# A strip phase with the last key's centre tap behind its barrier and the spectra loaded ahead of the gate rows

## The chip, the cores and the metric

The kernel runs on one Trainium2 chip, on 8 cores. Each core has five engines with instruction lists of their own: TensorE (PE, with its weight loads as PEld), VectorE (DVE), ScalarE (ACT), GpSimd (POOL) and SyncE (SP), which issues the transfers between device memory and the cores' on-chip memory. The metric is the device time in microseconds of the slowest core. Every core does the whole input projection, and from there on its own strip of the output, so that a core's end after the projection hangs on its own work.

## What is computed

One step of a diffusion backbone of one layer, for a prompt of 128 tokens and a sample of 1024 tokens on a grid 64 wide, model width 1024, all in float32. A layer is, cut to what matters:

```
h    = rmsnorm(x) * (1 + scale_m) + shift_m
proj = h @ w_in                       # columns: hyena (3 x 512) | mLSTM q, k, v, o (4 x 512) | 16 gates
u    = dwconv1d(hyena columns);  x0, x1, v = split(u);  v = v * x1
y_hy = (irfft(rfft(v) * rfft(kernel)) + bias * v) * x0
q, k = silu(dwconv1d(q and k columns));  k = k * HD ** -0.5
h_f, h_b = mlstm_scan forward and backward over chunks of 128 tokens, with gates i and f
y_ml = rmsnorm(h_f + h_b) * sigmoid(o)
x    = x + gate_m * (concat(y_hy, y_ml) @ w_out)
x    = x + gate_f * ffn(rmsnorm(x) ...)       # gated MLP with a 3x3 depthwise convolution
```

The 1-d convolution has three taps: `u[t-1] * w0 + u[t] * w1 + u[t+1] * w2 + b`. The mLSTM scan is also returned as a new state.

## The kernel before

The program is a row of phases. At the end of each phase (line 284) all engines wait for one another, and the next phase's lists begin. Two phases matter here.

**The projection phase** (`project_and_hyena`) goes through 18 items; an item is a block of 128 projected columns for all 1152 tokens, or three token tiles. TensorE makes the product of an item in PSUM. For a key block ACT then writes the centre tap with the bias into a staging buffer (line 1227), DVE adds the two other taps (lines 1477 and 1479), ACT takes the Silu (1234), POOL scales by `HD ** -0.5` (952), and SP stores the block to device memory (777, 778). Between the items run the forward transform, whose spectra are stored block by block (line 796), and the gates' recurrences. In the last items the core's strip of x is loaded, squared and summed; ACT takes the root (1179), DVE the reciprocal (1326), and POOL multiplies the strip's eight chunks by it (`scale_inputs`, line 441).

The last item, number 17, is the last key block. Before the change, its centre tap and four of the eight x scalings stand in the projection phase; the two other taps, Silu, scaling and store, and the other four x scalings, stand in the next phase. SP's last issue of the projection phase is the store of the last spectra (796).

**The strip phase** (`strip_tail`) works on the columns that a core owns. Its order is written out by hand, one list for each engine, with semaphores between them:

- TensorE turns the gates (lines 2496, 2497), makes back transforms 0 and 1 from the first half of the spectra (456, 458), with the selection of the gate rows (2532) between them; then the products of eight strip blocks, four of queries and four of the hyena gate x0 (2504), each over eight chunks of x. It waits for the second half of the spectra, makes back transforms 2 and 3, waits for the keys and for the taps of all eight blocks, turns the prompt's keys (2546), and goes on with scores (2575), start states (2585) and numerators (2558).
- ACT scales and shifts the eight chunks (2677), two instructions a chunk; between chunks 0 and 1 it copies the turned gate rows (2682), between chunks 3 and 4 it takes the last key's Silu (2685).
- DVE adds the last key's two taps (2759), copies the turned gate columns (2763), selects the gate rows (2778, 2780), clears the chunks' edges (2790), scales back transforms 0 and 1 (2770), and adds the taps of the four query blocks (2799). Then it waits for the gate rows of direction 1: decay arguments (2360, 2363), carried weights (2375, 2382). Behind these in its list stand the taps of the four x0 blocks (2799), the weighted queries (2389, 2391), and back transforms 2 and 3.
- POOL makes its four x scalings, scales the last key (2463), and does direction 0 of decay arguments, carried weights and queries when those gate rows are there.
- SP loads two weight units (2257) and, between them, stores the selected gate rows (2422); it stores the last key when it is scaled (2425, 2426); it waits for the stored rows and loads them back, broadcast to all partitions, one transfer of 1080 KB for each direction (2430); it waits for the last spectra's store and for back transform 1, and loads the second half of the spectra, 2048 KB, into the place of the first (433); then the start state, the keys, the values, and further weights.

All of these transfers go to one queue.

Of the kernel before, what the change touches and what calls it, by code (L numbers as in the profile page):

```python
# [19 lines left out]
ACT = mybir.ActivationFunctionType  # L20

P = 128
D = 1024
KD = D // P
# [5 lines left out]
CH = DH // P  # L30
# [36 lines left out]
PA = {}  # L67
# [325 lines left out]
SLOTS = 6  # L393
STRIP_PAD = 1024

PARITIES = ((1, (0, 1, 2, 7)), (0, (4, 3, 6, 5)))
# [40 lines left out]
def scale_inputs(nc, mem, chunks, done=None):  # L437

    strip = mem["strip"]
    for k in chunks:  # L440
        ins = nc.gpsimd.tensor_tensor(strip["squares"][:, k, :], strip["x_in"][:, k, :], strip["rstd"][:], ALU.mult)
        if done:
            ins.then_inc(done, 1)
# [18 lines left out]
def project_and_hyena(nc, io, mem, dram, x, rstd, h_hi, h_lo, stage, first_memory, last_kernel, spec_out, last_out, last_spectrum, strip_loads):  # L462
# [31 lines left out]
    with Phase(nc, "proj") as ph:  # L494
# [128 lines left out]
        def stage_of(n):  # L623
            return stage[:, place_of(n) % ST, :]
# [14 lines left out]
        def around(n):  # L639

            a = 3 * 512 * (n % 2) + P
            return flat[:, a - 1:a + WT + 1]
# [97 lines left out]
        def last_key(n):  # L740

            b = items[n][1] - NQ
            return dict(out=stage_of(n), src=around(n), head=items[n][1] % CH,
                        taps=[par[:, PA["ml_conv_w"] + 8 * t + b:PA["ml_conv_w"] + 8 * t + b + 1] for t in range(3)])
# [167 lines left out]
        def _(pool):  # L912
# [29 lines left out]
            for n in range(len(items)):  # L942
                u = items[n][2]
                if n == 9:
                    split_constants_lo(0)
                constants_between(n, 0)
                if n == len(items) - 1:
                    pool.wait_ge(x_inverted, 1)
                    scale_inputs(nc, mem, range(0, KD // 2))
                elif kind(n) == "k":  # L950
                    pool.wait_ge(silued, count(n, "k"))
                    nc.gpsimd.tensor_scalar(stage_of(n), stage_of(n), HD ** -0.5, 0.0, ALU.mult, ALU.add).then_inc(scaled, 1)
                if constants_first(n):
                    constants_between(n, 2)
                if n == last_item(u) and u + 2 < len(units) - 1:
                    split_unit_lo(u + 2)
                if not constants_first(n):
                    constants_between(n, 2)
# [156 lines left out]
        def _(act):  # L1115
# [71 lines left out]
            for n in range(len(items)):  # L1187
# [35 lines left out]
                else:  # L1223
                    w, bias = taps_of(n)
                    if k != "x1":
                        wait_stage_free(act, n)
                    nc.scalar.activation(target(n), product_at(n), ACT.Identity, scale=w[1], bias=bias).then_inc(center_done, 1)  # L1227
                    if n == 16:
# [928 lines left out]
def strip_tail(nc, io, mem, dram, last_out, last_spectrum, strip_loads):  # L2157
# [15 lines left out]
    with Phase(nc, "strip") as ph:  # L2173
# [42 lines left out]
        causal = cut["causal"].rearrange("p (k d t) -> p k d t", k=2, d=2)  # L2216
        key_tapped, key_conved, key_silued, key_scaled = (ph.sem(n) for n in ("key_tapped", "key_conv_done", "key_silu_done", "key_scaled"))
        raw_in = [ph.sem(f"weights_loaded{i}") for i in range(SLOTS)]
# [199 lines left out]
        def _(sp):  # L2418
# [6 lines left out]
            sp.dma_start(dram["k"][last_key["head"]][:, 0:LS], last_key["out"][:, 0:LS]).then_inc(last_out, 16)  # L2425
            sp.dma_start(dram["k"][last_key["head"]][:, LS:T], last_key["out"][:, PROMPT]).then_inc(last_out, 16)
            sp.wait_ge(rows_out, 32)
            for d in range(2):
                src = dram["scan_rows"][d:d + 1].rearrange("o r i t -> o (r i t)").broadcast_to([P, G * 3 * SG])
                sp.dma_start(rows[:, d].rearrange("p r i t -> p (r i t)"), src).then_inc(rows_in[d], 16)  # L2430

            sp.wait_ge(last_spectrum, 16)
            sp.wait_ge(back, 2)
            load_strip_spectrum(sp, mem, dram, 1, spectrum_in)

# [21 lines left out]
        def _(pool):  # L2457
            gtt = nc.gpsimd.tensor_tensor
            step = Chain(pool, pool_step)

            scale_inputs(nc, mem, range(KD // 2, KD), scaled)
            pool.wait_ge(key_silued, 1)
# [205 lines left out]
        def _(act):  # L2668
# [10 lines left out]

            shift(sq, mem["gain_mix"], 0, IN_PARTS, None, shifted, range(0, 1))  # L2680
            act.wait_ge(gates_turned, 1)
            A(rows_turned[:], ps[:, 1, 0:3 * P].rearrange("p (i t) -> p i t", t=P), ACT.Copy).then_inc(rows_copied, 1)
            shift(sq, mem["gain_mix"], 0, IN_PARTS, None, shifted, range(1, KD // 2))
            act.wait_ge(key_conved, 1)
            A(last_key["out"], last_key["out"], ACT.Silu).then_inc(key_silued, 1)
            act.wait_ge(scaled, KD // 2)
            shift(sq, mem["gain_mix"], 0, IN_PARTS, None, shifted, range(KD // 2, KD))

# [65 lines left out]
        def _(dve):  # L2754
            step = Chain(dve, dve_step)
            for t, sem in ((0, key_tapped), (2, key_conved)):
                if t:
                    dve.wait_ge(key_tapped, 1)
                stt(out=last_key["out"], in0=last_key["src"][:, t:t + WT], scalar=last_key["taps"][t], in1=last_key["out"],
                    op0=ALU.mult, op1=ALU.add).then_inc(sem, 1)  # L2760
            dve.wait_ge(gates_turned, 1)
            dve.wait_ge(tables_in, 16)
            nc.vector.tensor_copy(col[:], ps[:, 0, 0:3 * P].rearrange("p (i t) -> p i t", t=P)).then_inc(cols_copied, 1)
            def keep_back(c):
# [250 lines left out]
```

## Time and profile before

| | us |
|---|---|
| median of 2 runs | 679.28 (679.04 to 679.51) |
| the profiled execution | 679.21 |
| its span, core 6, the slowest | 677.3 |
| spans of cores 0 to 7 | 675.7, 670.1, 674.9, 674.8, 676.5, 676.6, 677.3, 670.4 |
| busy on core 6: PE, PEld | 623.5 (92%), 560.9 (83%) |
| busy on core 6: DVE, ACT, POOL | 393.6 (58%), 205.8 (30%), 156.4 (23%) |

The span is the time from a core's first instruction to its last; the profiled execution is longer than that by what lies around it. Each core's times count from its own start. A core's matmuls overlap and their ends are modelled, so that a busy TensorE can still run at half of its speed: the column PEclk of the stages gives the clock that was granted, 1.00 for 2.4 GHz, 0.50 for 1.2 GHz, and what lies between for a mixture. In the rows below, PEq, ACTq, SPq and so on are an engine's sequencer, "DRAIN" on line 284 is an engine coming to the end of its list in a phase, and "us to landing" counts from a transfer's issue.

### The profile page before, as it was taken

The numbers are of one execution on the slowest core, as the hardware profiler recorded it, in microseconds if no ns is written. First come the engines' busy times: TensorE is split into PE (matmuls) and PEld (weight loads), VectorE is DVE, ScalarE is ACT, GpSimd is POOL, SyncE is SP. The second block draws the span as 40 slices with busy tenths as digits, with TensorE's granted clock in tenths as the row PEclk, the third lists the DMA queues.
The fourth block names the chain that finished last, engine by engine and source line by source line (L and its number), as shares of the span: only waits on it lengthen the run. The fifth ranks groups of instructions, "written<-read, shape, count | busy, mean of one in ns | idle before, by whom it ended". The sixth has DMA issues, their size and how long they took to land. (4 is left out here: it accounts for less than half of the span.)

```text
span 677.3 us, 10106 instructions; the slowest of 8 cores (670.1 to 677.3 us)
## 1 busy us (share of the span) xinstructions
PE 623.5 (92%) x4071; PEld 560.9 (83%) x4071; DVE 393.6 (58%) x881; ACT 205.8 (30%) x335; POOL 156.4 (23%) x140
## 2 busy tenths in 40 slices
PE   4588897799999999999999897999999999999995
PEld 1244796677778989999998797999897999999995
DVE  3287747921112542498898734645955888888212
ACT  3355697411213222224212543010123322222001
POOL 2333298722020221230000406245000001101000
PEclk9989998999999999999999999599999999999999
DMA  5999261479870206445446898990335767675840
GB/s 133 312 336 333 74 218 63 171 251 324 275 234 1 63 0 203 148 148 170 95 100 212 273 277 276 317 308 17 124 105 194 232 197 236 195 236 181 250 138 35
DMA packets 74278, 126.25 MB, mean 186 GB/s; under 512 B 5133, under 2 KB 62197, under 8 KB 68599
## 3 DMA queue, kind: packets, MB, share of 16 engines
q1 hardware_dynamic: 73795, 125.56, 58.0%
q8 instruction: 32, 0.52, 0.3%
q14 instruction: 15, 0.12, 0.1%
q10 hardware_dynamic: 436, 0.04, 0.1%
HBM read 110.30 MB, written 15.29 MB: 185 GB/s over the span
## 5 line engine op out<-in xcount | busy, mean ns | idle before, releaser
L2504 PE MATMUL psum<-strip_squares,strip_weights 128*128 128x180 f32 (+1 forms) x896 | 142.4, 321 | 0.9 <-DVE strip_squares L2888 0.8
L2504 PEld LDWEIGHTS psum<-strip_squares,strip_weights 128*128 128x128 f32 x896 | 140.4, 190 | 2.6 <-issue 1.6
L260 PE MATMUL psum<-head_big_hi,w_hi 128*128 128x256 f32 (+3 forms) x386 | 102.4, 332 | 3.3 <-POOL head_big_lo L679 3.3
L2905 DVE SCALAR_TENSOR_TENSOR strip_conv_acc<-psum,par,strip_conv_acc 128x120 f32<-128x120 f32 (+1 forms) x352 | 92.3, 340 | 17.7 <-ACT strip_conv_acc L2734 17.7
L262 PE MATMUL psum<-head_big_lo,w_hi 128*128 128x256 f32 (+3 forms) x386 | 99.5, 325 | 0.0
L264 PE MATMUL psum<-head_big_hi,w_lo 128*128 128x256 f32 (+3 forms) x386 | 99.4, 325 | 0.0
L260 PEld LDWEIGHTS psum<-head_big_hi,w_hi 128*128 128x128 f32 x386 | 66.5, 189 | 15.8 <-issue 11.4
L264 PEld LDWEIGHTS psum<-head_big_hi,w_lo 128*128 128x128 f32 x386 | 66.4, 189 | 4.3
L262 PEld LDWEIGHTS psum<-head_big_lo,w_hi 128*128 128x128 f32 x386 | 66.4, 189 | 4.2
L915 POOL TENSOR_TENSOR w_lo<-w_raw,w_hi 128x2048 fp32r<-128x2048 f32 (+1 forms) x6 | 28.1, 4681 | 103.2 <-ACT w_hi L1121 103.2
L2734 ACT ACTIVATE strip_conv_acc<-psum,par 128x144 f32<-128x144 f32 x44 | 20.8, 472 | 81.8 <-PE psum L2504 81.7
L2489 POOL TENSOR_TENSOR strip_gated<-strip_conv_acc 128x144 f32<-128x144 f32 x22 | 10.3, 492 | 150.6 <-DVE strip_conv_acc L2905 150.6
L2504 PE MATMUL psum<-strip_gated,strip_weights 128*128 128x144 f32 x352 | 43.3, 286 | 0.0
L2504 PEld LDWEIGHTS psum<-strip_gated,strip_weights 128*128 128x128 f32 x352 | 43.2, 190 | 0.0
L260 PE MATMUL psum<-w_hi,head_big_hi 128*128 128x272 f32 (+1 forms) x144 | 41.3, 287 | 0.0
L264 PE MATMUL psum<-w_hi,head_big_lo 128*128 128x272 f32 (+1 forms) x144 | 41.0, 284 | 0.0
L262 PE MATMUL psum<-w_lo,head_big_hi 128*128 128x272 f32 (+1 forms) x144 | 40.9, 284 | 0.0
L1227 ACT ACTIVATE head_stage<-psum,par 128x1154 f32<-128x1154 f32 x8 | 10.5, 1314 | 58.4 <-PE psum L264 58.4
L260 PEld LDWEIGHTS psum<-w_hi,head_big_hi 128*128 128x128 f32 x144 | 27.2, 189 | 0.0
L262 PEld LDWEIGHTS psum<-w_lo,head_big_hi 128*128 128x128 f32 x144 | 27.1, 188 | 0.0
L264 PEld LDWEIGHTS psum<-w_hi,head_big_lo 128*128 128x128 f32 x144 | 27.1, 189 | 0.0
L1477 DVE SCALAR_TENSOR_TENSOR hyx_x<-psum,par,hyx_x 128x1154 f32<-128x1154 f32 x4 | 5.7, 1420 | 36.2 <-ACT hyx_x L1227 36.2
(338 smaller groups left out, 1027.3 us busy)
## 6 DMA issues: line engine op xcount, KB each, us to landing
strip_weights<-ffn_w_up SPq DMA_DIRECT2D x22, 1024.0 KB, 5.1
later_ada<-ada_w SPq DMA_DIRECT2D x16, 1024.0 KB, 8.4
filt_ada<-ada_w SPq DMA_DIRECT2D x8, 1024.0 KB, 14.8
w_raw<-w_in SPq DMA_DIRECT2D x8, 1024.0 KB, 7.0
strip_weights<-ffn_w_down SPq DMA_DIRECT2D x8, 1024.0 KB, 5.8
strip_weights<-w_in SPq DMA_DIRECT2D x6, 1024.0 KB, 13.8
rownorm_x<-x_sample SPq DMA_DIRECT2D x8, 512.0 KB, 8.5
scratch_kt<-kt_spec SPq DMA_DIRECT2D x4, 1024.0 KB, 4.1
```

The lines of the kernel that those rows point to most:

```text
L260: ins = nc.tensor.matmul(out, wh, x_hi(k, i), start=begin, stop=False)
L262: ins = nc.tensor.matmul(out, wh, x_lo(k, i), start=False, stop=False)
L264: ins = nc.tensor.matmul(out, wl, x_hi(k, i), start=False, stop=end)
L915: nc.gpsimd.tensor_tensor(weight_part("lo", u), raw(u), weight_part("hi", u).bitcast(F32), ALU.subtract)\
L1227: nc.scalar.activation(target(n), product_at(n), ACT.Identity, scale=w[1], bias=bias).then_inc(center_done, 1)
L1477: stt(out=out, in0=src[:, 0:WT], scalar=w[0], in1=out, op0=ALU.mult, op1=ALU.add).then_inc(tap_done, 1)
L2489: gtt(g[:, n, :], acc[:, (4 * i + 2 + j) % 8, :], acc[:, (4 * i + j) % 8, :], ALU.mult).then_inc(gated, 1)
L2504: ins = nc.tensor.matmul(out, weight_block(u, k, j), x_of(k), start=first and k == 0, stop=last and k == n - 1)
L2734: A(own_grid(acc[:, n % 8, :]), strip_grid(up_bank(n))[:, :, 1:1 + OWN_W], ACT.Identity, scale=tap_weight(i, loc, 4), bias=ffn_bias(i, loc ...
L2905: ins = stt(out=out, in0=strip_grid(up_bank(n))[:, r0 + dy:r1 + dy, 1 + dx:1 + dx + OWN_W], scalar=tap_weight(i, loc, t), in1=out, op0=ALU ...
```

## The change

The centre tap of the last key (item 17) is no longer written in the projection phase. ACT writes it as its first instruction of the strip phase, and DVE waits for it ahead of the two other taps; DVE's copy of the turned gate columns now stands ahead of these taps. Of the eight x scalings on POOL two instead of four stand in the projection phase, and six in the strip phase; ACT shifts chunks 0 and 1, then chunks 2 to 5 as they are scaled, takes the last key's Silu, and shifts chunks 6 and 7. On SP the load of the second half of the spectra, with its two waits, stands ahead of the loads of the gate rows, with theirs.

```diff
+SCALED_BEFORE = 2
...
-                    scale_inputs(nc, mem, range(0, KD // 2))
+                    scale_inputs(nc, mem, range(0, SCALED_BEFORE))
...
-                    nc.scalar.activation(target(n), product_at(n), ACT.Identity, scale=w[1], bias=bias).then_inc(center_done, 1)
+                    if n < len(items) - 1:
+                        nc.scalar.activation(target(n), product_at(n), ACT.Identity, scale=w[1], bias=bias).then_inc(center_done, 1)
...
+            sp.wait_ge(last_spectrum, 16)
+            sp.wait_ge(back, 2)
+            load_strip_spectrum(sp, mem, dram, 1, spectrum_in)
             sp.wait_ge(rows_out, 32)
             for d in range(2):
                 src = dram["scan_rows"][d:d + 1].rearrange("o r i t -> o (r i t)").broadcast_to([P, G * 3 * SG])
                 sp.dma_start(rows[:, d].rearrange("p r i t -> p (r i t)"), src).then_inc(rows_in[d], 16)
-
-            sp.wait_ge(last_spectrum, 16)
-            sp.wait_ge(back, 2)
-            load_strip_spectrum(sp, mem, dram, 1, spectrum_in)
...
-            scale_inputs(nc, mem, range(KD // 2, KD), scaled)
+            scale_inputs(nc, mem, range(SCALED_BEFORE, KD), scaled)
...
-            shift(sq, mem["gain_mix"], 0, IN_PARTS, None, shifted, range(0, 1))
+            A(last_key["out"], last_key["src"][:, 1:1 + WT], ACT.Identity, scale=last_key["taps"][1], bias=last_key["bias"]).then_inc(key_centered, 1)
             act.wait_ge(gates_turned, 1)
             A(rows_turned[:], ps[:, 1, 0:3 * P].rearrange("p (i t) -> p i t", t=P), ACT.Copy).then_inc(rows_copied, 1)
-            shift(sq, mem["gain_mix"], 0, IN_PARTS, None, shifted, range(1, KD // 2))
+            shift(sq, mem["gain_mix"], 0, IN_PARTS, None, shifted, range(SCALED_BEFORE))
+            for k in range(SCALED_BEFORE, 6):
+                act.wait_ge(scaled, k + 1 - SCALED_BEFORE)
+                shift(sq, mem["gain_mix"], 0, IN_PARTS, None, shifted, range(k, k + 1))
             act.wait_ge(key_conved, 1)
             A(last_key["out"], last_key["out"], ACT.Silu).then_inc(key_silued, 1)
-            act.wait_ge(scaled, KD // 2)
-            shift(sq, mem["gain_mix"], 0, IN_PARTS, None, shifted, range(KD // 2, KD))
+            act.wait_ge(scaled, KD - SCALED_BEFORE)
+            shift(sq, mem["gain_mix"], 0, IN_PARTS, None, shifted, range(6, KD))
...
+            dve.wait_ge(gates_turned, 1)
+            nc.vector.tensor_copy(col[:], ps[:, 0, 0:3 * P].rearrange("p (i t) -> p i t", t=P)).then_inc(cols_copied, 1)
+            dve.wait_ge(key_centered, 1)
             for t, sem in ((0, key_tapped), (2, key_conved)):
...
-            dve.wait_ge(gates_turned, 1)
             dve.wait_ge(tables_in, 16)
-            nc.vector.tensor_copy(col[:], ps[:, 0, 0:3 * P].rearrange("p (i t) -> p i t", t=P)).then_inc(cols_copied, 1)
```

## Rows read from the trace of the kernel before

**Rows 1.** Spans of two cores, with the mean granted clock of TensorE.
```profile
core 5: 676.6 us, clock 0.973
core 6: 677.3 us, clock 0.978
```
**Rows 2.** Chain of waits, core 6: start us, length us, what.
```profile
402.71 20.88 DMA strip_spectrum<-scratch_ys
...
439.19 0.93 PE psum L2546 x4
```
**Rows 3.** Time line of TensorE, core 6: start us, length us, instructions [idle before, releaser].
```profile
385.70 0.74 PE L2496 MATMUL psum<-ident,front_gates 128*128 128x128 f32 x5 [3.11 <-PEq L284]
...
395.13 23.61 PE L2504 MATMUL psum<-strip_squares,strip_weights 128*128 128x216 f32 x128
423.63 7.12 PE L456 MATMUL psum<-strip_consts,strip_spectrum 128*128 128x80 f32 x32 [4.90 <-DMA strip_spectrum<-scratch_ys]
```
**Rows 4.** Stages of core 6: length, busy us, granted clock, DMA share, GB/s.
```profile
386.00:404.00 18.00, 18.00 (x134) 18.00 (x132) 8.63 (x31) 9.61 (x21) 3.65 (x5) 1.00 1.00 293
418.00:424.00 6.00, 1.10 (x7) 0.77 (x5) 5.83 (x13) 3.28 (x4) 5.50 (x7) 0.82 0.99 347
424.00:436.00 12.00, 12.00 (x58) 12.00 (x58) 9.68 (x17) 0.00 (x0) 3.09 (x2) 0.50 1.00 334
439.00:444.00 5.00, 5.00 (x23) 4.63 (x24) 2.27 (x11) 1.88 (x2) 2.33 (x4) 0.67 0.99 254
```
**Rows 5.** Chain of waits, core 5.
```profile
406.13 25.93 PE psum L2504 x128
432.05 3.53 PE psum L456 x32
...
440.00 0.48 PE psum L2546 x4
```
**Rows 6.** Waits of core 5, 384 to 445: total us, times, longest.
```profile
PE psum L2496 <- PEq L284: 3.5, 1, 3.5
```
**Rows 7.** Two stages of core 5.
```profile
386.00:404.00 18.00, 14.82 (x76) 14.85 (x77) 5.59 (x24) 10.01 (x20) 4.91 (x8) 0.63 0.92 256
404.00:418.00 14.00, 14.00 (x63) 13.70 (x63) 2.27 (x7) 1.51 (x3) 1.47 (x1) 0.75 0.80 240
```
**Rows 8.** Time line of ACT, core 6, around the phase change.
```profile
382.63 1.31 ACT L1227 ACTIVATE head_stage<-psum,par 128x1154 f32<-128x1154 f32 x1 [1.00 <-PE psum L264]
...
391.77 3.04 ACT L2677 ACTIVATE strip_squares<-strip_squares,mod,gain_mix 128x192 f32<-128x192 f32 x8
```
**Rows 9.** Time line of POOL, core 6, around the phase change.
```profile
380.93 3.29 POOL L441 TENSOR_TENSOR strip_squares<-strip_x_in,strip_rstd 128x216 f32<-128x216 f32 x4 [1.24 <-DVE strip_rstd L1326]
...
391.95 1.20 POOL L2463 TENSOR_SCALAR head_stage<-head_stage 128x1154 f32<-128x1154 f32 x1 [3.33 <-ACT head_stage L2685]
```
**Rows 10.** Line 284, core 6, 376 to 390: ns min/median/max, first and last start.
```profile
L284 PEldq DRAIN  x1: 3350/3350/3350, 379.3 to 379.3; - x1
L284 POOLq DRAIN  x1: 3374/3374/3374, 380.9 to 380.9; - x1
...
L284 SPq DRAIN  x1: 7/7/7, 385.4 to 385.4; - x1
```
**Rows 11.** Time line of SP's queue, core 5.
```profile
385.42 3.20 SPq L796 DMA_DIRECT2D scratch_ys<-hyf_v_spectrum  x1
...
402.58 1.31 SPq L2430 DMA_DIRECT2D strip_rows<-scratch_scan_rows  x2
406.20 0.37 SPq L433 DMA_DIRECT2D strip_spectrum<-scratch_ys  x1
```
**Rows 12.** Time line of DVE, core 6.
```profile
416.25 1.08 DVE L2360 TENSOR_TENSOR strip_decay<-strip_rows,strip_consts 128x640 f32<-128x640 f32 x2 [7.77 <-DMA strip_rows<-scratch_scan_rows]
...
428.74 3.10 DVE L2799 SCALAR_TENSOR_TENSOR strip_x<-psum,par,strip_x 128x180 f32<-128x180 f32 x8
```
**Rows 13.** Transfers of core 5: KB each, median us to landing.
```profile
strip_spectrum<-scratch_ys SPq DMA_DIRECT2D x1, 2048.0 KB, 21.4
```

More of the change, by code:

```diff
@@ L742, in last_key @@
             b = items[n][1] - NQ
-            return dict(out=stage_of(n), src=around(n), head=items[n][1] % CH,
+            return dict(out=stage_of(n), src=around(n), head=items[n][1] % CH, bias=par[:, PA["ml_conv_b"] + b:PA["ml_conv_b"] + b + 1],
                         taps=[par[:, PA["ml_conv_w"] + 8 * t + b:PA["ml_conv_w"] + 8 * t + b + 1] for t in range(3)])
@@ L2216, in strip_tail @@
         causal = cut["causal"].rearrange("p (k d t) -> p k d t", k=2, d=2)
-        key_tapped, key_conved, key_silued, key_scaled = (ph.sem(n) for n in ("key_tapped", "key_conv_done", "key_silu_done", "key_scaled"))
+        key_centered, key_tapped, key_conved, key_silued, key_scaled = (ph.sem(n) for n in ("key_centered", "key_tapped", "key_conv_done", "key_silu_done", "key_scaled"))
         raw_in = [ph.sem(f"weights_loaded{i}") for i in range(SLOTS)]
```

## The prediction

> **What bounds the kernel now.** First the spans: no core waits for another in the part that changes, so the slowest core's own end counts; core 6 ends at 677.3 us and core 5 at 676.6 [rows 1]. The profiled execution took 679.21 us, so 1.9 us lie around core 6's span; it stands 0.07 us under the median of 679.28.
>
> Then the chain of waits of core 6. From the phase change on it is TensorE's, except for one stretch: the load of the spectra's second half is issued at 402.71, lands 20.88 us later, at 423.59, and only at 439.19 does TensorE turn the keys [rows 2]. The time line says the same from TensorE's side: the eight strip products run from 395.13 for 23.61 us, to 418.74, then TensorE sits idle for 4.90 us [rows 3]. The third view is the granted clock by stage: 1.00 before that wait, 0.82 in the stage that holds it, 0.50 from 424 to 436, 0.67 from 439 to 444 [rows 4]. With the two levels of 2.4 and 1.2 GHz, 0.82 of 6 us means half clock from 421.8, and 0.67 of 5 us means until 442.3. So the two back transforms, 423.63 to 439.19, ran wholly at half clock: 7.8 us each.
>
> Core 5 shows another pattern. It has no idle before these transforms; they take 432.05 to 440.00 together, 7.95 us, and the keys are turned then [rows 5]. It lost its time earlier: TensorE waited 3.5 us at the phase change [rows 6], and the clock of the next two stages is 0.63 and 0.75 [rows 7], half clock until 411.0. From the turned keys to the end the two cores need 677.3 − 439.19 = 238.1 and 676.6 − 440.00 = 236.6 us; the difference is the 3.1 us that core 6 still had at half clock (439.2 to 442.3), which cost half of themselves. So **end = time of the turned keys + 236.6 + half of the slow time behind it**, and the question is when the keys are turned.
>
> **The change, part by part.**
>
> *The phase change.* Out go one tap of 1.31 us on ACT [rows 8] and two of four scalings on POOL, 3.29/4 = 0.82 us each, 1.64 us [rows 9]. On core 6 TensorE's list is done at 379.3 + 3.35 = 382.65, POOL's at 384.3, and SP's at 385.4; TensorE resumes at 385.70 [rows 3, 10]. SP is last, with a store whose issue took 3.20 us on core 5 (385.42 to 388.62) [rows 11]; nothing of it moves. Bounds: a gain of 2.75 us (385.4 − 382.65) if SP's issue became short, no loss. I take 0, since SP's list ahead of the phase change is the same. So the idle of 3.1 and 3.5 us stays, and core 5 still loses its clock there.
>
> *Behind the phase change.* ACT gets 1.31 us more ahead of its last two shifts, so they end at about 396.1 instead of 391.77 + 3.04 = 394.81 [rows 8]. The first strip product needs the eighth chunk only in its last eighth: 395.13 + 7/8 × 23.61/8 = 397.7. Cover: the two back transforms ahead of 395.13. Without it the 1.3 us would stand on the path. POOL's six scalings take at most 6 × 0.82 = 4.9 us, and ACT's shifts, 0.76 us a chunk, follow them. The last key's Silu is behind the tap and two more chunks (2 × 3.04/4 = 1.5), so its scaling on POOL ends at 391.95 + 1.20 + 2.8 = 396.0 [rows 9]. SP waits there for the key's stores; it then waits for the second back transform (395.1) and issues the spectra at about 397 to 398 instead of 402.71. DVE's copy now precedes the two key taps; they end some 1.5 us later, under the same cover. I cost all this at 0.
>
> *The spectra.* The queue serves transfers in the order of issue, and behind the spectra now come the two gate-row loads. The spectra, 2.0 MB, take the slot of the rows, 2.1 MB, which had landed by 416.25, when DVE's wait for them ended [rows 12]; that is before 418.74. The idle of 4.90 us goes, and with it the slow transforms: the pair takes core 5's 7.95 us, and TensorE is through at 418.74 + 7.95 = 426.7, 12.5 us earlier.
>
> *What is late next.* The rows land where the spectra landed, at 423.59. DVE starts its decay arguments and its half of the carried weights with them, and the taps of the hyena gate's four blocks stand behind these in its list: 416.25 to 428.74 + 3.10 = 431.84, 15.6 us [rows 12]. TensorE waits for these taps before it turns the keys: 423.59 + 15.6 = **439.2**. That is where it stood before: the 12.5 us become idle time. The idle is longer than the one that lowered the clock, so the keys are turned at half clock. How long? On core 6 the clock was back 3.1 us after the denser products began (439.2 to 442.3), on core 5 4.9 us after (strip products from 406.13, 411.0). That is 1.6 to 2.5 us of cost, against 1.6 before. Core 6 ends at 677.3 to 678.2.
>
> *Core 5.* SP is to wait for the second back transform ahead of the gate rows, and here, at half clock, that wait ends late: the spectra go out at 406.20 as before, the rows behind them instead of at 402.58 [rows 11]. The spectra's load landed 21.4 us after its issue, with the rows ahead of it [rows 13]; the rows now land there, at 427.6, if the queue doesn't run dry (0 to 4.0 us more; I take 0, since the DMA share of that stage is 0.80, near full). Plus 15.6 gives 443.2 for the turned keys: **3.2 us later** than 440.00, idle that wasn't there. End: 676.6 + 3.2 = 679.8. Whether 3.2 us of idle lowers the clock is open: 3.11 us on core 6 did not (1.00 behind it), 3.5 us here did [rows 3, 4, 6, 7]. If it does, 1.6 to 2.5 us come on top: 681.4 to 682.3. I take 680.6, between the two.
>
> **Sum:** core 5 becomes the slowest, 680.6 + 1.9 = **682.5 us**, 3.2 us (0.5%) slower. Own range of this case: 681.7 (no fall) to 688.2 (682.3 + 4.0 + 1.9).
>
> **Rivals.** A measurement here tells 2% (13.6 us) from no change.
>
> *Slower: the low clock lasts.* On core 6 it stayed low for 18.7 us after TensorE resumed (423.63 to 442.3), with TensorE busy all the time [rows 4]. If the scores and numerators from the turned keys on start into the same, they lose 9.3 us: core 5 ends at 679.8 + 9.3 = 689.1, 691.0 us; with the queue run dry as well, 695. It decides if TensorE's idle lowers the clock and the scores don't raise it. For it: 18.7 us; against it: both returns within 5 us of the denser products. The Trainium skill, TensorE: Matmul & The Clock Gate, section "What's actually happening", says that throttled is the default and that activity lifts it. By that rule the scores, which are activity, would bring the clock back early and the sum stays at 682.5; the trace agrees for the products, but not for the back transforms, which were busy at 0.50 for 12 us. Chance 0.15.
>
> *Quicker: the rows aren't pushed back whole.* The DMA share while the rows were served is 0.80 on core 5 [rows 7]; if rows and spectra fill each other's gaps, 0.2 × 14 = 2.8 us come back, core 5 turns its keys at 440.4 and core 6 at 436.4: 677.0 + 1.9 = 678.9 us. Less than 676.6 + 1.9 = 678.5 needs core 5's own path to shrink, which never waited for the spectra; that takes a shorter SP issue too, so that the clock doesn't fall at the phase change (up to 2.75 us: 675.8). Chance 0.2.
>
> *It doesn't do what it says:* the key's scaling comes so late that the spectra go out hardly earlier, TensorE still waits and the clock still falls there: core 6 as before, core 5 at 676.6 to 679.8, 679.2 to 681.7 us. Against it: 5 us between 397 and 402.71. Chance 0.07.
>
> **Numbers.** Forecast 0.58, the rivals 0.15, 0.2 and 0.07. Time 682.5. Leaving out the tail above 689.5 (most of the slow rival) and below 676.5, under 2 in 10, the range is 676.5 to 689.5. Faster by over 2% (under 665.7) needs waits to go that I can't name: 0.02. Slower by over 2% (over 692.9) is the slow rival with the queue run dry, or the clock low for longer: 0.06. Within: 0.92.
>
> **What would show it.** In the profile after: SP still last at the phase change; no wait for spectra ahead of the third back transform; DVE's wait for the gate rows 7 us longer on core 6; TensorE idle some 12 us ahead of the turned keys on core 6 and 3 us on core 5, released by DVE's taps; a clock of 0.50 in some 3 to 5 us behind. Wrong would be: rows landing before 420 on core 6, a phase change without idle, or half clock for more than 8 us behind the turned keys.

## The result, and the profile after

The changed kernel took 684.9 us (median of 12 runs) against 679.86 us for the kernel before (median of the runs made beside it). The ratio is **1.006, with a 95% interval of 1.0042 to 1.0078**: slower by 5.0 us between the medians and by some 4 us by the ratio, which compares means, and "no difference" by the 2% measure. In some executions, whatever the kernel, the cores of a die get a lower clock and take some per cent longer (756.93 us in one of the eleven runs of the kernel before); the ratios, and the medians given for the experiments, leave such runs out. The prediction said 682.5 us and 0.5% slower. The profiled execution took 685.81 us; its slowest core is core 2.

Spans and mean granted clock of the changed kernel; the last two answer to [rows 1]. The slowest core is another one.

```profile
core 2: 683.9 us, clock 0.963
...
core 5: 682.8 us, clock 0.966
core 6: 679.2 us, clock 0.965
```

TensorE's time line of core 2 of the changed kernel (start us, length us, instructions, idle before and what released it), for [rows 3]:

```profile
389.70 1.30 PE L2497 MATMUL psum<-ident,front_gates 128*128 128x128 f32 x5 [3.84 <-PEq L284]
...
391.22 6.95 PE L457 MATMUL psum<-strip_consts,strip_spectrum 128*128 128x80 f32 x32
...
407.71 25.69 PE L2505 MATMUL psum<-strip_squares,strip_weights 128*128 128x216 f32 x128
433.24 3.69 PE L457 MATMUL psum<-strip_consts,strip_spectrum 128*128 128x80 f32 x32
...
445.15 1.09 PE L2547 MATMUL psum<-ident,strip_keys 128*128 128x128 f32 x4 [3.80 <-DVE strip_x L2804]
...
452.49 2.34 PE L2586 MATMUL psum<-strip_rows,front_gates 128*128 128x160 f32 x16
```

The wait for spectra of 4.90 us that core 6 had in [rows 3] is gone: the third back transform (433.24) follows the strip products at once. In its place stands an idle of 3.80 us ahead of the turned keys, released by DVE's taps. The chain of waits of core 2 runs through the gate rows and DVE, where [rows 2] ran through the spectra:

```profile
408.88 20.57 DMA strip_rows<-scratch_scan_rows
...
441.12 0.75 DVE strip_rows L2384
...
445.15 1.09 PE psum L2547 x4
```

DVE's time line of core 2, for [rows 12]: from the landed rows (429.47) to the last tap (441.90 + 3.10 = 445.00) it is 15.5 us, as before (15.6).

```profile
429.47 1.16 DVE L2362 TENSOR_TENSOR strip_decay<-strip_rows,strip_consts 128x640 f32<-128x640 f32 x2 [6.33 <-DMA strip_rows<-scratch_scan_rows]
...
441.90 3.10 DVE L2804 SCALAR_TENSOR_TENSOR strip_x<-psum,par,strip_x 128x180 f32<-128x180 f32 x8
```

SP's queue of core 2, for [rows 11]. The store is again the last thing ahead of the phase change, and the rows now go out behind the spectra:

```profile
385.61 3.52 SPq L797 DMA_DIRECT2D scratch_ys<-hyf_v_spectrum  x1
...
407.96 0.37 SPq L434 DMA_DIRECT2D strip_spectrum<-scratch_ys  x1
408.37 0.96 SPq L2435 DMA_DIRECT2D strip_rows<-scratch_scan_rows  x2
```

Stretches of TensorE on core 2 (length, busy us, granted clock, DMA share, GB/s), for [rows 4, 7]. The clock is at half in the first stretch, back in full, and at half again around the turned keys. The second fall is new for a core of this kind: core 5 before had none.

```profile
391.00:407.00 16.00, 16.00 (x77) 0.50 0.72 234
433.00:442.00 9.00, 8.35 (x75) 1.00 1.01 344
442.00:449.00 7.00, 3.85 (x16) 0.55 1.00 270
```

**One row holds the whole effect.** Behind the first of the start-state products (line 2586, line 2585 before) nothing differs. On core 2 it is 683.9 − 452.49 = 231.4 us to the end. Cores 6 and 5 of the kernel before, whose rows follow (same view), have 677.3 − 445.83 = 231.5 and 676.6 − 445.07 = 231.5 us, and the other cores of both profiles agree with these within 0.1 us:

```profile
445.83 2.34 PE L2585 MATMUL psum<-strip_rows,front_gates 128*128 128x160 f32 x16
```

```profile
445.07 2.34 PE L2585 MATMUL psum<-strip_rows,front_gates 128*128 128x160 f32 x16
```

The slowest core starts them 452.49 − 445.83 = 6.7 us later, and its span is 6.6 us longer. 4.0 us of that already stand at the turned gates (389.70 against 385.70), on which more is said below the table. So the experiments below are read by this start, and by its distance from the turned gates (line 2497, the first product behind the phase change).

### The profile page after: what moved, and what is told of

The parts are those of the page before. It is cut to its first block and busy times, and to the rows that moved or that the text cites. A ratio compares the mean times of both kernels' runs of the same rounds, so it can differ in the third digit from the quotient of the medians.

```text
span 683.9 us, 10107 instructions; the slowest of 8 cores (674.6 to 683.9 us)
## 1 busy us (share of the span) xinstructions
PE 636.0 (93%) x4071; PEld 568.9 (83%) x4071; DVE 391.4 (57%) x881; ACT 206.0 (30%) x335; POOL 157.6 (23%) x140
## 5 line engine op out<-in xcount | busy, mean ns | idle before, releaser
L2505 PE MATMUL psum<-strip_squares,strip_weights 128*128 128x180 f32 (+1 forms) x896 | 144.5, 324 | 0.9 <-DVE strip_squares L2893 0.8
L2505 PEld LDWEIGHTS psum<-strip_squares,strip_weights 128*128 128x128 f32 x896 | 142.2, 192 | 2.9 <-issue 1.6
L2490 POOL TENSOR_TENSOR strip_gated<-strip_conv_acc 128x144 f32<-128x144 f32 x22 | 10.3, 492 | 150.6 <-DVE strip_conv_acc L2910 150.6
```

The source lines that it names most:

```text
L2490: gtt(g[:, n, :], acc[:, (4 * i + 2 + j) % 8, :], acc[:, (4 * i + j) % 8, :], ALU.mult).then_inc(gated, 1)
L2505: ins = nc.tensor.matmul(out, weight_block(u, k, j), x_of(k), start=first and k == 0, stop=last and k == n - 1)
```

## Experiments

Theory 1: the order of the loads is the whole loss. The rows land later, DVE's 15.5 us begin with them, the keys and all behind them wait, and the clock falls in that wait. Theory 2: the work moved behind the barrier costs as well. The first two rows are the executions of the section above. The other runs stood on three chips, so each is compared with the kernel before on its own chip. The last two columns are means over the cores of one profiled execution, in us: when the gates are turned, and how long it is from there to the start-state products.

| kernel | ratio to before, 95% interval | gates turned | gates to start states |
|---|---|---|---|
| before | 1 | 385.5 | 57.5 |
| changed | 1.006, 1.0042 to 1.0078 | 387.6 | 61.1 |
| order alone (first chip) | 1.0035, 0.9996 to 1.0074 | 396.7 | 58.1 |
| barrier part alone (first chip) | 1.0013, 0.9968 to 1.0058 | 396.5 | 53.6 |
| rows first (first chip) | 1.0025, 0.9985 to 1.0065 | 396.7 | 52.2 |
| both weight loads late (first chip) | 1.0055, 1.0024 to 1.0086 | 394.1 | 60.7 |
| changed, again (second chip) | 1.0061, 1.0038 to 1.0085 | 386.9 | 60.6 |
| products ahead of the keys (second) | 1.0051, 1.0033 to 1.0069 | 386.5 | 60.4 |
| taps first (second) | 0.9983, 0.9969 to 0.9996 | 387.4 | 54.2 |
| rows first, one load late (second) | 1.005, 1.0033 to 1.0068 | 384.7 | 62.0 |
| order alone, again (third) | 1.0079, 1.0056 to 1.0102 | 387.2 | 60.3 |
| one load late (third) | 1.0047, 1.0029 to 1.0066 | 383.8 | 62.4 |
| one load late, taps first (third) | 0.9969, 0.9951 to 0.9986 | 383.9 | 57.1 |
| before, same two edits (third) | 1.0044, 1.0019 to 1.0068 | 387.2 | 57.1 |

The gates are turned 2.1 us later on the mean in the changed kernel than in the kernel before, and no run ties that to the change: on the first chip the order alone and the barrier part alone turn them at 396.7 and 396.5, and the order alone again (387.2) is as late as the changed kernel again (386.9).

Off the first chip one can also see on how many cores the clock is at half behind the phase change: there the strip products begin 16.6 to 18.0 us behind the gates, on the others 9.4 to 11.1. It is four cores before, seven in the changed kernel, five in each of the two "again" rows, six with the products ahead of the keys, four with the taps first, seven in the last row, and none with one load late on the changed kernel. That number is not the loss. Over the cores at half clock alone, the last column is 56.6 us before, 61.3 and 61.5 in the two profiles of the changed kernel, 61.3 with the order alone, 56.8 with the taps first and 56.6 in the last row.

**Which half of the change costs?** Order alone: the kernel before with the change's lines in SP's list.

```diff
+            sp.wait_ge(last_spectrum, 16)
+            sp.wait_ge(back, 2)
+            load_strip_spectrum(sp, mem, dram, 1, spectrum_in)
             sp.wait_ge(rows_out, 32)
             ...   (the two row loads)
-            sp.wait_ge(last_spectrum, 16)
-            sp.wait_ge(back, 2)
-            load_strip_spectrum(sp, mem, dram, 1, spectrum_in)
```

> Only the order of the loads is changed: the spectra's second half ahead of the gate rows, the phase change as in the kernel before. Theory 1 (the order is the whole loss: the rows land some 4 us later on the slow cores, VectorE's chain of 15.5 us starts with them, the keys are turned 3 to 5 us later and the clock falls a second time): 684 to 685.5 us, 1.005 to 1.009 of the time before, and cores with two stretches of half clock in the trace. Theory 2 (the loss comes from the work moved behind the barrier): within 1.5 us of the time before, 679 to 681 us.

The barrier part alone is the rest of the change, with SP's list as before.

> Only the work behind the barrier is changed: centre tap and six scalings behind it, the rows loaded ahead of the spectra as before. Theory 1 (the order is the whole loss): 678.5 to 681 us, 0.998 to 1.002 of the time before, the strip products start no later after the barrier. Theory 2 (the work moved behind the barrier, and with it more cores whose clock falls at the phase change): 683 to 685.5 us.

Both stood on a chip on which the kernel before takes 716.8 us, and both intervals hold 1: the times tell nothing. The traces do: from the turned gates to the start states it is 58.1 us with the order alone and 53.6 with the barrier part alone. TensorE waits 8.31 us for DVE's taps on the slowest core of the first (453.26); in the second no core waits more than 1.31 us ahead of the keys. So the order alone was run again, on a chip where before takes 681.6 us:

> Once more only the order of the loads changed, beside the three that follow. Theory 1 (the order is the whole loss): 1.004 to 1.008 of the time before, TensorE idle ahead of the keys and released by VectorE's taps. Theory 2 (the work behind the barrier is at least half of the loss): 0.999 to 1.003.

Measured: 686.1 us, 1.0079 (1.0056 to 1.0102). TensorE on its slowest core, core 5, shows the changed kernel's pattern:

```profile
389.10 1.30 PE L2496 MATMUL psum<-ident,front_gates 128*128 128x128 f32 x5 [4.39 <-PEq L284]
...
444.10 1.09 PE L2546 MATMUL psum<-ident,strip_keys 128*128 128x128 f32 x4 [3.50 <-DVE strip_x L2799]
```

The changed kernel itself was measured again on the second chip:

> The changed kernel itself, beside the three that follow. Theory 1 (the rows behind the spectra are the whole loss): from the turned gates to the turned keys it needs 52 to 55 us, TensorE idle for 2 to 9 us ahead of the keys and released there by VectorE's taps, on every core; time 1.004 to 1.009 of the kernel before. Theory 2 (the work behind the barrier counts too): that stretch is longer than in the run with the order alone (46.8 to 54.2 us) by over 2 us.

It gave 1.0061 (1.0038 to 1.0085): the same as the order alone within the intervals, and its stretch of 60.6 us equals the 60.3 of the order alone. Theory 2 falls: the order alone costs as much as the whole change, and the barrier part costs nothing that these runs can see. By itself the barrier part was timed only on the first chip.

**Is it the rows, through DVE's list?** In the changed kernel the taps are moved ahead of the decay arguments:

```diff
-            for b in range(CH):
+            for b in range(2 * CH):
                 strip_conv(b)
             decay_arguments(nc.vector, 1)
             carried_weights(nc.vector, 1, step)
-            for b in range(CH, 2 * CH):
-                strip_conv(b)
```

> The changed kernel with VectorE's order changed: the taps of the hyena gate's four blocks stand ahead of the decay arguments and the carried weights. If the keys' turn itself is what the chain holds up: keys turned 3 to 9 us earlier, when the back transforms end, and the time falls by up to 5 us. If what follows needs the carried weights anyway (theory 1: the rows bound the stage whatever stands behind them): the keys are turned earlier, the same idle comes back at the scores or at the normaliser's products, and the time stays within 1.5 us of the changed kernel.

Measured: 679.75 us, 0.9983 (0.9969 to 0.9996), 5.5 us less than the changed kernel on the same chip and faster than the kernel before. On its slowest core, core 1, where the gates were turned as late as 391.55, TensorE runs on:

```profile
391.55 0.88 PE L2497 MATMUL psum<-ident,front_gates 128*128 128x128 f32 x5 [4.80 <-PEq L284]
...
442.19 0.63 PE L2547 MATMUL psum<-ident,strip_keys 128*128 128x128 f32 x4
...
448.05 2.41 PE L2586 MATMUL psum<-strip_rows,front_gates 128*128 128x160 f32 x16 [0.48 <-issue]
```

This is the experiment that shows the cause, and in it my expectation for theory 1 fell ("the same idle comes back at the scores"). The keys, two chunks of scores and the filling products, 442.19 to 447.57 here, need the taps but not the carried weights. With the taps in front they run beside DVE's work on the rows; with the taps behind it they run after it. The rows' lateness cost as much as it did because independent work stood behind it in DVE's list.

A rival remains: the taps in front might be a gain in any order of the loads, and the kernel before was not run with this edit alone. Its traces speak against it: in the profile before no core waits for the taps ahead of the keys, and with both edits of the last row the cores at half clock need 56.6 us, as without them.

**What is the second fall of the clock worth?** Five products were put into the idle ahead of the keys:

```diff
+            pe.wait_ge(hy_kept, 2)
+            pe.wait_ge(conved, CH)
+            keep_busy(6, 2)
+            for b in range(CH + 1, 2 * CH):
+                pe.wait_ge(conved, b)
+                keep_busy(6, 1)
             pe.wait_ge(conved, 2 * CH)
```

> The changed kernel with five extra products on TensorE in its idle time ahead of the turned keys (two when the back transforms are done, one behind each of three blocks of the taps; their result is not used). Theory 1a (the second fall of the clock is part of the loss): keys turned at the same time, no half clock behind them, 2 to 4 us less than the changed kernel. Theory 1b (only the lateness of the rows counts): the fall is gone or not, and the time stays within 1 us of the changed kernel, or 0.5 to 1 us more for the products themselves.

Measured: 1.0051 (1.0033 to 1.0069), which can't be told from the changed kernel's 1.0061. On core 2, half clock after the phase change as there, the clock stays full:

```profile
436.00:452.00 16.00, 16.00 (x94) 1.00 1.00 294
```

From the turned keys to the start states it needs 450.57 − 445.38 = 5.2 us, against 452.49 − 445.15 = 7.3 on core 2 of the changed kernel and 8.15 on its core 5 (443.14 to 451.29). So the fall costs 2 to 3 us, but the products end late, and the keys are turned later by about as much: 55.2 us behind the gates on the mean of the cores, 53.3 in the changed kernel beside it. Expectation 1a held for the clock and not for the time.

**Is the fall at the phase change the cause?** The last store ahead of it takes SP 1.6 to 4.2 us in the changed kernel. First both weight loads in front of it were moved behind the barrier (`strip_in` as their semaphore in both):

```diff
-                    for i in range(2):
-                        sp.dma_start(*unit_place(mem, io, i)).then_inc(strip_in, 16)
...
+            for u in range(2):
+                sp.dma_start(*unit_place(mem, io, u)).then_inc(strip_in, 16)
             load_unit(sp, 2)
```

> The changed kernel with the two weight loads that stand ahead of the last spectra store (1.5 to 1.9 us of issue) moved behind the barrier. Theory A (the store's issue of 1.6 to 4.2 us is long because of the two loads in front of it): its issue drops under 1 us, TensorE's idle at the phase change drops from 3.0 to 4.6 us to about 2 us, no core falls to half clock there, and the cores look like core 0 of the changed kernel: 675 to 679 us. Theory B (the store is slow by itself): idle and clock as before, 683 to 686 us. Theory C (the loads are needed): the first strip product waits for its weights, up to 5 us, and the time is 680 to 688 us with the idle there.

On the first chip, 1.0055 (1.0024 to 1.0086). Theory A held for the store (0.32 us of issue on core 2, shown next) and the idle (0.49 us on all eight cores). Theory C held too: on five cores the strip products wait 1.2 to 3.3 us for weights. DVE's taps are late all the same: TensorE idles 5.9 to 8.8 us ahead of the keys on every core.

```profile
391.47 0.32 SPq L797 DMA_DIRECT2D scratch_ys<-hyf_v_spectrum  x1
```

Then only the second load was moved (`load_unit(sp, 1)` behind the barrier, the waits of slot 1 counted one load further):

```diff
-                    for i in range(2):
-                        sp.dma_start(*unit_place(mem, io, i)).then_inc(strip_in, 16)
+                    sp.dma_start(*unit_place(mem, io, 0)).then_inc(strip_in, 16)
...
-            load_unit(sp, 2)
+            for u in (1, 2):
+                load_unit(sp, u)
```

> The changed kernel with the second of the two weight loads moved behind the barrier, and nothing else. Expected by the run with rows first: the issue of the last spectra store near 0.3 us, idle at the phase change 0.8 us on all cores, no half clock there. Theory 1 (the rows bound the stage): the back transforms run at full clock and end near 420, the keys still wait for VectorE's taps, now 10 to 13 us idle, with half clock behind; keys turned 2 to 4 us earlier than in the changed kernel since the gates are turned earlier: 676 to 682 us. Rival (the fall at the phase change is what costs): 668 to 674 us.

Measured: 684.07 us, 1.0047 (1.0029 to 1.0066). TensorE on core 0 (its slowest), then two stretches of it:

```profile
386.38 0.74 PE L2497 MATMUL psum<-ident,front_gates 128*128 128x128 f32 x5 [0.77 <-PEq L284]
...
442.73 1.09 PE L2547 MATMUL psum<-ident,strip_keys 128*128 128x128 f32 x4 [15.38 <-DVE strip_x L2804]
...
449.59 2.34 PE L2586 MATMUL psum<-strip_rows,front_gates 128*128 128x160 f32 x16
```

```profile
388.00:426.00 38.00, 38.00 (x261) 1.00 0.89 265
...
443.00:450.00 7.00, 7.00 (x30) 0.78 0.96 268
```

No core falls to half clock at the phase change, and TensorE is through its back transforms at 442.73 − 15.38 = 427.35, 41.0 us after the gates, where core 2 of the changed kernel needs 51.7 (389.70 to 445.15 − 3.80). The end is where it was: all of that is idle ahead of the keys. The rival is out. So was my own sum for theory 1 (676 to 682 us): the gates came 3 us earlier, but DVE still began its decay arguments at 427.12 on this core, 40.7 us after the gates.

**Rows ahead of the key's stores.** In the changed kernel, the row loads were put in front of the wait for the scaled key:

```diff
+            sp.wait_ge(rows_out, 32)
+            ...   (the two row loads)
             sp.wait_ge(key_scaled, 1)
             ...   (the key's stores, the spectra)
```

> The changed kernel with the gate rows loaded ahead of the last key's stores, so that they wait for neither the second back transform nor the key's scaling. Theory 1: on a core whose clock fell at the phase change the rows are issued near 397 us (408 in the changed kernel), VectorE ends its taps near 428 to 432, the keys are turned when the back transforms end, near 441, without a second fall: 677 to 681 us, 4 to 8 us less than the changed kernel; on a core without that fall the keys are turned near 427. Rival (the keys wait for something else, the spectra or their own load): 683 to 686 us, as the changed kernel.

On the first chip the stretch to the start states fell to 52.2 us, the shortest of that chip, and the time could not be told from the kernel before (1.0025, 0.9985 to 1.0065). On the second chip it was run together with the single late load:

> The changed kernel with the gate rows loaded ahead of the key's stores and with the second of the two weight loads moved behind the barrier. Theory 1: from the turned gates to the turned keys 44 to 46 us as in the run with the rows first, no idle of 1 us or more at the barrier beyond what TensorE's own list leaves, no wait for weights at the first strip product: 1.0% to 2.5% under the changed kernel, 0.5% to 2% under the kernel before. Rival (the weights' second load is needed or the keys wait elsewhere): as the changed kernel, with an idle at the strip products or ahead of the keys.

Measured: 1.005 (1.0033 to 1.0068), the time of the rival, but with the idle in a place that neither theory named, ahead of the third back transform. On core 6:

```profile
427.64 7.12 PE L457 MATMUL psum<-strip_consts,strip_spectrum 128*128 128x80 f32 x32 [8.36 <-DMA strip_spectrum<-scratch_ys]
```

SP waited for the gate rows' store until 402.15 there, so the key's stores went out late and the spectra behind the rows, at 405.71; TensorE waited for the spectra, and the back transforms ran at half clock: the pattern of core 6 of the kernel before [rows 3, 4], longer.

**Both edits, on both kernels.** One load late and taps first, on the changed kernel:

> The changed kernel with both edits: the second weight load behind the barrier, and the taps of the hyena gate's four blocks ahead of the decay arguments on VectorE. Theory 1: every core looks like core 0 of the run with the taps first (667.9 us): no fall at the phase change, keys turned 42 to 44 us after the gates: 667 to 673 us, 0.982 to 0.991 of the kernel before. Rival (the load behind the barrier delays the spectra, and the back transforms wait for them with the clock falling): 676 to 682 us.

Measured: 678.71 us, 0.9969 (0.9951 to 0.9986): the lowest ratio of the study, faster than both kernels, yet short of the 667 to 673 us that I expected. The time is the rival's (676 to 682), but not its reason: no core waits for the spectra. The next load in the queue is now the late one, by 6.7 to 10.4 us on the eight cores. On the slowest, core 7:

```profile
437.31 1.12 PE L2547 MATMUL psum<-ident,strip_keys 128*128 128x128 f32 x4 [10.41 <-DMA strip_keys<-scratch_k]
```

The interval overlaps that of taps first alone, so the late load is not shown to add anything. And on the kernel before:

> The kernel before with the same two edits (second weight load behind the barrier, taps first on VectorE), rows ahead of the spectra. Theory 1: no fall at the phase change, but then every core waits for the spectra as core 6 did before, the clock falls there, the back transforms take 15.6 us: 675 to 681 us, so the change of the order is worth 5 to 10 us once the taps no longer stand behind the rows. Rival (with the taps moved the order does not matter): within 2 us of the run with both edits on the changed kernel.

Measured: 685.2 us, 1.0044 (1.0019 to 1.0068), above my range, and 6.5 us more than the run above on the same chip. With both edits the changed kernel is the better one, but that this is its order of the loads is not shown. From the gates to the start states both runs need the same 57.1 us, and the difference of the two profiles, 3.4 us on the mean, stands ahead of the turned gates. What theory 1 started from failed: the clock fell at the phase change on seven cores, and only core 4 waited for the spectra (4.43 us).

On core 2 of this run the store is issued in 0.32 us and SP is done at 385.8, but POOL, whose four scalings the change had cut to two, now is last: its list (line 284; ns, first and last start) ends at 384.1 + 3.4 = 387.5 us, TensorE idles 4.07 us and the clock falls. With the change's two scalings the same entry takes 2.19 us and the idle is 0.77 us (core 0 of the run with one load late). So the two scalings are 1.2 us of it; where the rest comes from is not shown.

```profile
L284 POOLq DRAIN  x1: 3366/3366/3366, 384.1 to 384.1; - x1
L284 DVEq DRAIN  x1: 419/419/419, 385.3 to 385.3; - x1
L284 SPq DRAIN  x1: 7/7/7, 385.8 to 385.8; - x1
```

## Why the prediction came out as it did

*The phase change.* It held that SP's store ends the phase, so the work taken away ahead of it saves nothing. On core 2 the POOL list is done at 386.4 and SP's at 389.4, and TensorE still idles 3.84 us:

```profile
L284 POOLq DRAIN  x1: 2186/2186/2186, 384.2 to 384.2; - x1
...
L284 SPq DRAIN  x1: 7/7/7, 389.4 to 389.4; - x1
```

The last run shows the other side: once the store is short, those two scalings do count. On the first chip it can be seen as well: TensorE's shortest idle at the phase change is 1.66 us with the order alone and 0.49 with the barrier part alone.

*Extra work behind the barrier at no cost.* It held: the order alone is no quicker than the whole change.

*The spectra's wait goes, the rows land in their slot, DVE's chain follows.* It held nearly to the row on core 5. Its DVE begins with the rows at 427.58 (forecast 427.6) and its keys are turned at 443.14 (forecast 443.2). That the rows landed so close to the forecast is in part luck, as two errors cancel. SP's wait for the second back transform held the spectra until 407.59 (forecast 406.20), with the queue at a share of 0.57 over 402 to 404. Then spectra and rows together took 20.0 us, where rows and spectra had taken 25.0 before (402.58 to 427.6). The transfers of core 5 (KB each, median us from issue to landing) were issued in the order spectra, rows, keys, values, and land one behind the other:

```profile
strip_keys<-scratch_k SPq DMA_DIRECT2D x1, 2304.0 KB, 26.1
strip_values<-scratch_v SPq DMA_DIRECT2D x1, 2304.0 KB, 32.3
strip_rows<-scratch_scan_rows SPq DMA_DIRECT2D x2, 1080.0 KB, 16.9
strip_spectrum<-scratch_ys SPq DMA_DIRECT2D x1, 2048.0 KB, 10.3
```

The spectra's 21.4 us [rows 13] became 10.3, and the rows took the rest. The Trainium skill, DMA: Bandwidth & Descriptors, section "Queues, rings and completion order", says that each DMA engine consumes the descriptors of a ring in ring order; these landings agree. The rival "the rows aren't pushed back whole" did not come: the keys were turned at 443.14 and not at 440.4. Its reason, two loads that fill each other's gaps, is not excluded, since the two together were 5 us quicker than before.

*Core 6 as the core that idles 12 us.* This step missed. Core 6 idled 3.65 us at the phase change this time and went to half clock there, so it became a core like core 5: its DVE waited 4.62 us for the rows (7.77 before, and 7 more were forecast), and TensorE idled 1.91 us ahead of the keys instead of some 12. The pattern that was forecast for it stood on core 0, 11.06 us of idle ahead of the keys:

```profile
383.56 0.74 PE L2497 MATMUL psum<-ident,front_gates 128*128 128x128 f32 x5 [1.73 <-PEq L284]
...
435.61 1.09 PE L2547 MATMUL psum<-ident,strip_keys 128*128 128x128 f32 x4 [11.06 <-DVE strip_x L2804]
```

Which kind a core is differs between executions of one kernel: cores 1 and 7 had half clock at the phase change in the first profile of the changed kernel and not in the second, on another chip. The slowest core is the worst of eight such draws, which the forecast, bound to two named cores, left out: core 2 turned its gates at 389.70, 0.5 us behind core 5 before, and its keys 2.0 us behind the forecast for core 5.

*"Whether 3.2 us of idle lowers the clock is open; I take 680.6, between the two."* This is the term that was mis-sized. On core 5 the idle was 2.15 us, as the back transforms ended 1.0 us later than before, and even behind so short an idle the clock stood at half from 442.3 on:

```profile
443.14 1.09 PE L2547 MATMUL psum<-ident,strip_keys 128*128 128x128 f32 x4 [2.15 <-DVE strip_x L2804]
```

```profile
442.00:449.00 7.00, 5.86 (x21) 0.52 0.99 249
```

From the keys to the start states it took 8.15 us there against 5.22 before (439.85 to 445.07 in core 5's time line): 2.9 us, where 0.8 was put into the sum and 2.5 was the upper bound. With it core 5 ends at 679.8 + 2.9 = 682.7; measured 682.8. The rest to the slowest core is core 2's later start. The formula itself (turned keys + 236.6 + half of the slow time behind) held: on core 2, 0.55 over 442 to 449 and an end near 449.5 leave 4.4 slow us behind the keys, and 445.15 + 236.6 + 2.2 = 683.95; measured 683.9.

*The slower rival*, half clock for 18.7 us behind the keys, is out; it was 3 to 6 us on the seven cores that had any. By the rule of the Trainium skill that the prediction cited (TensorE: Matmul & The Clock Gate, "What's actually happening"), activity releases the throttle. The products in the idle agree (clock 1.00 through 436 to 452), as do the scores. The first two back transforms do not: on core 2 they kept TensorE busy for all of 16 us (391 to 407) at 0.50, and there the measurement decides.

*"It doesn't do what it says"* is out: no third back transform of the changed kernel waits for spectra.

**Still open:** why the stretch from the gates grows by nearly as much as the gates come earlier (57.1 us against 54.2 with taps first, 62.4 against 60.6 without). The DMA share of 0.89 over 388 to 426 in the run with one load late fits a load queue that ends at the same moment whatever starts it; no run took bytes out of it.

## What to carry to other kernels

When one of two transfers on a busy queue is brought forward, price the one that is pushed back by everything that stands behind its consumer in that engine's list, not by its own wait. First look for work in that list that doesn't need the transfer, and put it ahead: here that turned a loss of 0.6% into a gain of about 0.2%. To compare versions, find the row behind which nothing differs, and read every run by its start.

## What the hardware showed that was not expected

The issue of one store was long behind two loads and short behind one: 3.52 us on core 2 of the changed kernel behind two weight loads, 0.32 to 1.04 us over the cores of the four second- and third-chip runs in which the second load was moved.

The length of the idle alone doesn't tell whether the clock falls. In the second profile of the changed kernel, core 4 was at half clock after 2.38 us (five turns in 1.30 us) and core 0 at full clock after 2.72 us (0.74):

```profile
386.14 1.30 PE L2497 MATMUL psum<-ident,front_gates 128*128 128x128 f32 x5 [2.38 <-PEq L284]
```

```profile
387.19 0.74 PE L2497 MATMUL psum<-ident,front_gates 128*128 128x128 f32 x5 [2.72 <-PEq L284]
```

On the first chip of the experiments, where the kernel before takes 716.8 us, the granted clock of dense stretches stood neither at full nor at half: 0.81 for 10 us on core 6 of the order alone, with TensorE busy throughout. Elsewhere the same products, 600 to 650, ran at 1.00: on all eight cores of the changed kernel, of the taps first on the second chip and of the order alone on the third.

```profile
625.00:635.00 10.00, 10.00 (x56) 0.81 0.67 202
```
